# Two steps of VectorE's slot loop in the sliding-window attention change places

**Profile.** How to read it: one execution, slowest core, us unless ns; L and a number is a source line. 1 busy time by engine, 2 the same in 40 slices (tenths; PEclk the granted TensorE clock), 3 DMA queues, 4 the chain that set the end, 5 groups by cost and what they waited for, 6 DMA issues and landing times.

```text
span 2661.9 us, 41029 instructions
## 1 busy us (share of the span) xinstructions
PE 2585.7 (97%) x16256; PEld 2090.5 (79%) x16256; DVE 1268.9 (48%) x2408; ACT 862.1 (32%) x1693; POOL 1043.7 (39%) x1310
## 2 busy tenths in 40 slices
PE   7999999999999999998999999999999998999999
PEld 6777787877777777776787888888887887777787
DVE  3225343344857566575524533543345006477743
ACT  4434353526324233322013310211113114555531
POOL 3232232324233232321567333444445454454552
PEclk9999999999999999999999999999999998999999
DMA  4111111111101111122332211111111114201122
GB/s 138 43 41 43 52 41 52 37 51 41 57 25 56 34 42 32 40 76 89 111 130 80 72 44 44 48 40 48 48 40 48 48 52 123 64 25 32 33 104 87
DMA packets 210126, 153.80 MB, mean 58 GB/s; under 512 B 5264, under 2 KB 192016, under 8 KB 209424
## 3 DMA queue, kind: packets, MB, share of 16 engines
q1 hardware_dynamic: 186256, 106.44, 13.4%
q10 hardware_dynamic: 23680, 44.74, 4.5%
HBM read 128.10 MB, written 23.07 MB: 57 GB/s over the span
## 4 chain that ended last, share of the span: by engine, by line
PE 86%; DVE 7%; ACT 3%; POOL 1%; issue 1%; DMA 1%; ACTq 0%; SPq 0%; DVEq 0%; POOLq 0%
PE gemm L620 22%; PE gemm L622 21%; PE gemm L621 21%; PE scores L669 2%; PE weighted L696 1%; PE probs_t L681 1%; PE scores L1180 1%; PE weighted L1204 1%; PE scores L1074 1%; PE probs_t L1190 1%; PE probs_t L911 1%; ACT inv_t L2182 1%; POOL norm_squares L594 1%; DMA x_scratch<-x_stage 1%; PE scores L819 1%
## 5 line engine op out<-in xcount | busy, mean ns | idle before, releaser
L581 POOL CAST w_hi<-w_raw 128x512 fp32r<-128x512 f32 x346 | 242.1, 700 | 1498.1 <-PE gemm L622 1431.9
L620 PE MATMUL gemm<-h_hi,w_hi 128*128 128x512 f32 x1904 | 777.6, 408 | 0.9 <-DVE h_lo L1656 0.9
L622 PE MATMUL gemm<-h_hi,w_lo 128*128 128x512 f32 x1904 | 744.7, 391 | 0.0
L621 PE MATMUL gemm<-h_lo,w_hi 128*128 128x512 f32 x1904 | 743.2, 390 | 0.0
L583 POOL TENSOR_TENSOR w_lo<-w_raw,w_hi 128x256 fp32r<-128x256 f32 x692 | 593.3, 857 | 54.7
L620 PEld LDWEIGHTS gemm<-h_hi,w_hi 128*128 128x128 f32 x1904 | 358.6, 188 | 79.2 <-issue 13.4
L622 PEld LDWEIGHTS gemm<-h_hi,w_lo 128*128 128x128 f32 x1904 | 357.6, 188 | 77.6
L621 PEld LDWEIGHTS gemm<-h_lo,w_hi 128*128 128x128 f32 x1904 | 359.0, 189 | 64.6 <-issue 1.9
L1642 DVE TENSOR_TENSOR scaled_product<-gemm,norm_rstd 128x512 f32<-128x512 f32 x108 | 74.7, 692 | 304.9 <-PE gemm L622 304.2
L1328 DVE CUSTOM_DVE_ANT_0 neg_logits<-scores,bias_tile 128x128 f32<-128x128 f32 (+1 forms) x192 | 67.6, 352 | 148.6 <-PE scores L669 142.9
L620 PE MATMUL gemm<-xn_hi,w_hi 128*128 128x512 f32 x288 | 118.6, 412 | 9.6 <-DVE xn_lo L1797 9.2
(11 more groups left out here) (532 smaller groups left out, 4345.0 us busy)
## 6 DMA issues: line engine op xcount, KB each, us to landing
w_raw<-in_w_in SPq DMA_DIRECT2D x73, 512.0 KB, 3.9
w_raw<-in_a_w_in SPq DMA_DIRECT2D x48, 512.0 KB, 3.7
gates_scratch<-o_f ACTq DMA_DIRECT2D x32, 256.0 KB, 2.0
merge_gates<-gates_scratch ACTq DMA_DIRECT2D x4, 2048.0 KB, 13.7
w_raw<-in_a_w_out SPq DMA_DIRECT2D x16, 512.0 KB, 3.6
w_raw<-in_b_w_in SPq DMA_DIRECT2D x16, 512.0 KB, 3.9
x_rows<-in_x SPq DMA_DIRECT2D x8, 512.0 KB, 8.4
w_raw<-in_w_out SPq DMA_DIRECT2D x8, 512.0 KB, 3.6
```

What stands on the lines that cost most here:

```text
L581: Q(pool.tensor_copy(weight_part(u, 0, ks), raw[:, s, ks, :]))
L620: pe.matmul(dst, w_high, hi(k, h), start=first, stop=False)
L621: pe.matmul(dst, w_high, lo(k, h), start=False, stop=False)
L622: m = pe.matmul(dst, w_low, hi(k, h), start=False, stop=last)
```

**Starting point.**

- time, median of 3: 2661.53 us (2659.47 to 2664.01)
- the profiled execution: its time, its span: 2664.01 us, 2661.9 us
- TensorE matmul busy: 2585.7 us, 97%
- VectorE busy: 1268.9 us, 48%
- ScalarE busy: 862.1 us, 32%
- GpSimd busy: 1043.7 us, 39%
- granted TensorE clock, 2300 to 2550 us: 1.00
- in 2300 to 2550 us, of each 50 us: TensorE / VectorE busy: 48.4 to 49.7 / 33.2 to 39.4

**Computes.**

```python
q, z = jnp.split(h @ w_in, 2, axis=-1)
q = q * (HEAD_DIM ** -0.5)
def block_fn(args):                      # one block of 128 queries against 256 keys
    logits = jnp.einsum('btkgd,bskd->bkgts', qb, kb).astype(jnp.float32) + alibi
    logits = jnp.where(valid, logits, -jnp.inf)
    m = jnp.maximum(jnp.max(logits, axis=-1), sink)
    p = jnp.exp(logits - m[..., None])
    denom = jnp.sum(p, axis=-1) + jnp.exp(sink - m)
    o = jnp.einsum('bkgts,bskd->btkgd', p.astype(vb.dtype), vb).astype(jnp.float32)
    o = o / denom.transpose(0, 3, 1, 2)[..., None]
out = lax.map(block_fn, (jnp.arange(n_blocks), q_blocks))
y = out * jax.nn.silu(z)
return y @ w_out
```

**Change tried.**

`normalised2` of the part before is called ahead of `biased2` of the current part in VectorE's slot, instead of behind it. No instruction is added, removed or changed in shape.

```diff
@@ -1906,10 +1906,10 @@
                         dve.wait_ge(E("scaled_used"), 100 + 2 * i + h + 1)
                         z = zs2[:, i % 2, HALF * h:HALF * h + HALF]
                         V(v.scalar_tensor_tensor(z, z, 1.0, scaled_s[:, h, :], ALU.add, ALU.mult))
+                if 0 <= c - 1 < 4 * QP:
+                    normalised2(c - 1)
                 if 0 <= c < 4 * QP:
                     biased2(c)
-                if 0 <= c - 1 < 4 * QP:
-                    normalised2(c - 1)
                 if 0 <= c - 3 < 4 * QP:
                     gated2(c - 3)
                 for i in range(QP):
```

**Outcome.** New time over old: 1.0070, so slower.

| | before | after |
|---|---|---|
| time, median of 4 | 2662.00 us (2659.47 to 2664.01) | 2679.67 us (2678.76 to 2681.88; three further executions took 2677.87 to 2685.20) |
| ratio to before | | 1.0070, 95% interval 1.0055 to 1.0085 |
| span of the profiled execution | 2661.9 us | 2679.6 us |
| first to last biasing of the 32 parts | 2303.88 to 2544.05, 240.2 us | 2303.55 to 2562.67, 259.1 us |
| mean distance of two biasings (31 distances) | 7.75 us | 8.36 us |

The kernel became 0.7% slower. All of it arose in the changed stage: from the first biasing of part 0 to that of part 31 it took 18.9 us longer (259.1 - 240.2), and the stretches ahead of it and behind it are 0.3 and 0.9 us shorter.

A forecast was written before the change was run, and what follows sets the result against it. The prediction took TensorE to bound the stage. It summed -4.6 us of waits won and +7 us of waits in the last parts to about +2.5 us, and predicted 2664 us, range 2657 to 2672 us.

The forecast's parts named there:

- the waits for probabilities would shrink: TensorE's eight waits for normalised probabilities ahead of the transposes should go: -4.6 us at most.
- the swap closes a ring: Biasing, exponentials and normalising form one loop between slots: about 7.6 to 7.8 us, 9.1 with a half of z.
- the slip recovers while q and z alternate: Biasing falls behind TensorE in slots with z; while q and z alternate, this lag hovers between 1 and 3 us.
- the last six parts with z: Last four units, all z: 6 x 1.4 x 0.8, about 7 us; TensorE waits about 4 us, up to 7.
- -4.6 + 7: Forecast sum: probability waits won, less TensorE's waits in the last parts; about +2.5 us, less than 0.2%.
- The case that it named as the strongest for a slower kernel: Biasing's lag never recovers in mixed slots: 16 halves at 1.4 us, less slack and gain, about +14 us, 2675 us.
- about 4 us of slack would absorb the slip: Biased scores are wanted roughly 4 us after they are ready, so biasing's lag harms nothing until that is used up.

**Why the prediction was wrong.**

The main cause: with normalising ahead of biasing, a part's biasing, its exponentials on ScalarE, its normalising and the next part's biasing form one chain, a ring, that runs through all slots. That chain took 259.1 us over the stage where TensorE had needed 240.2, and TensorE had to wait for it. The chain that ended last agrees: before, its six largest shares in the stage were TensorE's lines; after, exponentials, biasing and normalising led, and no line of TensorE was among those that make up 97.3% of it. The experiment shows it: with the second half of z's SiLU moved behind the copy of the weighted sums, so that neither z's tanh nor its SiLU step lies in the chain, the time went from 2679.67 back to 2663.80 us, 1.0002 of the kernel before.

- **That the waits for probabilities would shrink** was right: 4.6 us became 2.0.
- **That the swap closes a ring** was right. Its size came out as forecast, 7.6 to 7.8 us for a slot without z against 7.78 measured, 9.1 with z against 9.27. The first figure was partly luck: it is the mean of two kinds of slot, eleven of some 7.3 us and five of some 8.9, next to three others, and the forecast knew only one kind.
- **That the slip recovers while q and z alternate** was the step that failed. The prediction let the slip hover between 1 and 3 us there, put its cost at nothing and charged only the last six parts with z, at up to 7 us. Of the 31 distances from one part's biasing to the next, 12 hold a SiLU step of z. The four of them in the last six parts did become 6.3 us longer in all. But the eight ahead of them became 10.5 us longer, and the slots without z, which should have won this back, gave 1.1 us: from part 2 on they took 7.79 us on average where the same slots had taken 7.86. So every half of z counts, wherever it stands, and some 13.7 of the 17.8 us of TensorE's waits at the weighted sums fell ahead of the last six parts. The net should have been the whole sum, 12 x 9.27 + 19 x 7.78 = 259.1 us, less the 240.2 us of before: 18.9 us where the prediction had -4.6 + 7, about 2.5. Its own ring lengths, added up over the 12 distances with z and the 19 without, give 12 x 9.1 + 19 x 7.7 = 255.5 us, already 15 us more than before. The case that it named as the strongest for a slower kernel, 2675 us with a slip that never recovers, was this mechanism (it counted 16 halves; 12 of them lie between two biasings).
- **That about 4 us of slack would absorb the slip** was wrong in place and in weight. It counted the time until the score buffer is written again. A tighter hand-over was another: before, VectorE had emptied the bank of weighted sums at 2407.69 us and TensorE wrote it again at 2408.70, 1.0 us later (0.4 to 1.2 us in the eight parts ahead of it), and there the 17.8 us of waits appeared. Yet with a second bank, which took these waits away, the kernel took 2681.99 us, and the waits reappeared at the scores and the transposes. Slack can take a loss once: the first two distances, in which TensorE's own work is short, became 3.2 us longer with z out of the chain too, and no time was lost there. It doesn't change the pace.
- **What the ring's length holds besides**: with most of GpSimd's weight work of this stage left out (the gain and the low parts of the q and z weights) the kernel took 2668.11 us. Slots without z then averaged 7.37 us, and the five of some 8.9 us took 7.38 to 8.15. So GpSimd's work holds a part of the loss. It overlaps z's part, as 11.6 us won here and 15.9 us won with z out of the chain are more than the whole loss. What the kernel before would take without this work was not measured.
- **z's place alone** is no cause: moving its SiLU step in the kernel before left it at 2662.39 us, 0.9998. Only together with normalising ahead of biasing does it cost time.

TensorE's account agrees: its waits on VectorE in the stage grew by 15.2 us (from 5.0 to 20.2), and in two stretches its granted clock fell after a wait, which by the clock's rows is worth an estimated 3.4 us (the share of full speed missing, over 10 us in all). Together that is 18.6 us, for the 17.7 us between the two spans. This says where TensorE's time went, not that a steadier clock would have saved it.

**What to carry to other kernels.**

Before a step is moved ahead of another on an engine, write down the chain that leads from this slot's step to the same step of the next slot, over all engines, and add it up over the whole stage against the time of the engine that sets the pace. A chain that is longer on average loses the difference, less what slack can take once, and here a second buffer gave nothing back. A step that is off that chain (here normalising, beside the next exponentials) can cost less where it stands, with 4.6 us of waits for it, than in the chain, where the stage became 18.9 us longer. Being on the chain that ended last is not yet a loss: with z out of it, the ring still held most of that chain and no time was lost, as it was no longer than TensorE's slots. A wait's name tells where the pace is felt, not what sets it: the second bank removed 17.8 us of waits and no time.

**What the runs showed of the hardware.**

VectorE's small operations stretched beside GpSimd's. The first operation of the normalising, 128 by 4 elements from two inputs, took 0.16 us in 20 of the 32 parts after the change. In the other twelve it took 0.45 to 0.72 us, in eleven of them while GpSimd ran a two-input operation; before the change only one of 32 was stretched. One of the twelve:

```profile
2400.15 0.70 DVE L1879 TENSOR_TENSOR stats<-stats 128x4 f32<-128x4 f32 x1 [2.16 <-ACT stats L2491]
```

GpSimd at the same time:

```profile
2399.29 2.35 POOL L587 TENSOR_TENSOR swa_y_lo<-swa_y,swa_y_hi 128x256 fp32r<-128x256 f32 x3
```

One of these three takes 2.35 / 3 = 0.78 us, so the second ended at about 2400.86, just where VectorE's operation ended (2400.15 + 0.70). With GpSimd's gain and low parts of the q and z weights left out, the operation's mean fell from 308 to 172 ns over the stage. The Trainium skill, page "SBUF — State Buffer", section "Who interferes with whom", says that "A DVE instruction with two SBUF inputs contends with a GpSimd instruction that reads SBUF"; the 0.70 us instead of 0.16, ending where GpSimd's operation ended, agree with it.

TensorE's granted clock fell after the two longest of the new waits. After 1.99 us of idle time ahead of the weighted sums at 2372.91 it was 0.54 in 2374 to 2376 us and 0.60 in 2376 to 2378, near the lower level of 1.2 GHz, where the kernel before had 1.00:

```profile
2372.91 1.09 PE L1204 MATMUL weighted<-prob_t,v_rows 128*64 128x128 f32 x16 [1.99 <-DVE swa_y L1891]
2373.93 1.88 PE L1180 MATMUL scores<-k_dup,q_t 64*128 64x256 f32 x8
...
2376.33 0.63 PE L621 MATMUL gemm<-xn_lo,w_hi 128*128 128x512 f32 x1
```

The scores took 1.88 us there instead of 1.13, and a projection matmul 0.63 instead of 0.39. After 1.98 us of idle time at 2531.06 it was 0.50 in 2532 to 2534 us; after 1.86 us at 2331.07 and 1.85 us at 2565.64 it stayed at 1.00. As the ring set the pace, it is open whether this cost any time of its own; it was not tried apart.
